# Setup loads put ahead of the first weight slabs, and modulation row products cut into quarters inside the HGRN recurrence

### What does this kernel compute?

```python
def _layer(x, cond, p, lb, rot, s0):
    mod = jax.nn.silu(cond) @ p['ada_w'] + p['ada_b']
    sh1, sc1, g1, sh2, sc2, g2 = jnp.split(mod[:, None, :], 6, axis=-1)
    h = x * (1.0 + sc1) + sh1
    mix, finals = _token_mix(h, p, lb, rot, s0)
    x = _layernorm(ALPHA * x + g1 * mix, p['ln_g'][0], p['ln_b'][0])
    h = x * (1.0 + sc2) + sh2
    ffn = _peer(h, p['peer_wq'], p['peer_subkeys'], p['peer_u'], p['peer_v'])
    x = _layernorm(ALPHA * x + g2 * ffn, p['ln_g'][1], p['ln_b'][1])
    return x, finals

# the HGRN recurrence, one step per chunk of tokens
def step(s, inp):
    qi, ki, vi, gi = inp
    rel = jnp.exp(jnp.where(tri, gi[:, :, :, None, :] - gi[:, :, None, :, :], -jnp.inf))
    attn = jnp.einsum('bhik,bhjk,bhijk->bhij', qi, ki, rel)
    o = (jnp.einsum('bhij,bhjv->bhiv', attn, vi)
         + jnp.einsum('bhck,bhkv->bhcv', qi * jnp.exp(gi), s))
    g_last = gi[:, :, -1:, :]
    s = (s * jnp.exp(g_last[:, :, 0, :, None])
         + jnp.einsum('bhck,bhcv->bhkv', ki * jnp.exp(g_last - gi), vi))
    return s, o
```

### What was edited?

Setup: the masks are loaded right behind the constants on the same semaphore (all engines wait for both), and the two copies of x to scratch go before any slab, with the queue waiting for them. The first two slabs and the early bias rows, which were issued before the masks, are issued after the setup has ended: slab 0 before layer 0's parameters, slab 1 and the bias behind them.

HGRN: a row chunk becomes a generator that stops between its eight products. In place of whole chunks at three points of a turn (after the key-query products, after level 1, after level 3), two products are issued at each of four successive points; points follow each direction's key-query product (0, 1) and each direction's scores (2 to 15), and the chunks start at points 0, 5 and 10. VectorE's sums of the chunks move from behind levels 1, 3, 5 to behind levels 1, 4, 6, and the state update on TensorE from level 5 to level 6.

```diff
         @block.sync
         def _(sp):
+            sp.dma_start(consts[:, :], A["consts"]).then_inc(const_loaded, 16)
+            sp.dma_start(arena[:, MASK_AT:MASK_AT + LEVELS * 2 * P], A["masks"]).then_inc(const_loaded, 16)
+            sp.dma_start(rows[0:8, :], A["c"].rearrange("a (k p) -> (a k) p", p=P)).then_inc(setup_loaded, 16)
...
+            sp.dma_start(x_dram[0:NS], A["x_sample"].rearrange("a (b p) d -> (a b) p d", p=P)).then_inc(copied, 16)
+            sp.dma_start(x_dram[NS:NB], A["x_prompt"].rearrange("a (b p) d -> (a b) p d", p=P)).then_inc(copied, 16)
+            sp.wait_ge(copied, 32)
...
-            def first_slabs():
-
-                load_slab(0, ("row", 0))
-                load_slab(0, ("row", 1))
-                sp.dma_start(EARLY_ROWS, A["ada_b"][bass.ds(0, 1), 0:EARLY * 512].partition_broadcast(GROUPS)
-                             .rearrange("p a n -> p (a n)")).then_inc(early_bias_loaded, 16)
-
-            sp.dma_start(consts[:, :], A["consts"]).then_inc(const_loaded, 16)
...
-            first_slabs()
-            sp.dma_start(arena[:, MASK_AT:MASK_AT + LEVELS * 2 * P], A["masks"]).then_inc(masks_loaded, 16)
-            sp.dma_start(x_dram[0:NS], A["x_sample"].rearrange("a (b p) d -> (a b) p d", p=P)).then_inc(copied, 16)
-            sp.dma_start(x_dram[NS:NB], A["x_prompt"].rearrange("a (b p) d -> (a b) p d", p=P)).then_inc(copied, 16)
@@
+                if l == 0:
+                    load_slab(l, names[0])
                 sp.dma_start(rows[0:60, :], A["dn_conv_w"][bass.ds(l, 1)].rearrange("a k (b p) -> (a k b) p", p=P)).then_inc(params_loaded, 16)
...
                 if l == 0:
-                    sp.wait_ge(copied, 32)
+                    load_slab(l, names[1])
+                    sp.dma_start(EARLY_ROWS, A["ada_b"][bass.ds(0, 1), 0:EARLY * 512].partition_broadcast(GROUPS)
+                                 .rearrange("p a n -> p (a n)")).then_inc(early_bias_loaded, 16)
                 sp.dma_start(X, x_dram.rearrange("b p d -> p b d")).then_inc(x_loaded, 16)
@@
                 for k in range(KC):
                     last = mm(out[0:GROUPS, :], condT[:, GROUPS * k:GROUPS * k + GROUPS], slab_at(l, ("row", i))[:, k, :],
                               start=(k == 0), stop=(k == KC - 1))
+                    if k < KC - 1:
+                        yield
                 last.then_inc(row_product, 1)
@@
-                def late_chunk(n, i):
-
-                    if i < IN_TURN[l][n]:
-                        no = chunk_no(l, n, i)
-                        if i == 2:
-                            pe.wait_ge(row_summed, no - 1)
-                        row_chunk(l, no, ps[(3, 7, 3)[i]])
+                CHUNK_POINTS = (0, 5, 10)
+
+                def late_products(n, running, point):
+
+                    for i in range(IN_TURN[l][n]):
+                        start = CHUNK_POINTS[i]
+                        if point == start:
+                            no = chunk_no(l, n, i)
+                            if i == 2:
+                                pe.wait_ge(row_summed, no - 1)
+                            running.append(row_chunk(l, no, ps[(3, 7, 3)[i]]))
+                        if start <= point < start + 4:
+                            next(running[i], None)
+                            next(running[i], None)
 
                 def hg_turn(n):
+                    running = []
                     for d in DIRS:
...
-                    late_chunk(n, 0)
+                        late_products(n, running, d)
                     for lv in range(LEVELS):
                         for d in DIRS:
...
-                        if lv in (1, 3):
-                            late_chunk(n, 1 if lv == 1 else 2)
+                            late_products(n, running, 2 + 2 * lv + d)
...
-                        if lv == 5:
+                        if lv == 6:
                             pe.wait_ge(row_summed, chunk_no(l, n, IN_TURN[l][n]))
                             for d in DIRS:
                                 w(hg.act, ("khat", d, n))
@@
-            dve.wait_ge(const_loaded, 16)
+            dve.wait_ge(const_loaded, 32)
             setup.dve.begin()
-            dve.wait_ge(masks_loaded, 16)
@@
-                        if lv % 2 == 1 and lv // 2 < IN_TURN[l][n]:
-                            row_sum(l, chunk_no(l, n, lv // 2), ps[(3, 7, 3)[lv // 2]])
+                        for i, after in enumerate((1, 4, 6)):
+                            if lv == after and i < IN_TURN[l][n]:
+                                row_sum(l, chunk_no(l, n, i), ps[(3, 7, 3)[i]])
                     scores(n, LEVELS - 1)
```

More of the change, by code:

```diff
@@ L249, in trunk_program @@
         const_loaded = sem("const_loaded")
-        masks_loaded = sem("masks_loaded")
         setup_loaded = sem("setup_loaded")
@@ L429, in _ @@
         def _(sp):
+            sp.dma_start(consts[:, :], A["consts"]).then_inc(const_loaded, 16)
+            sp.dma_start(arena[:, MASK_AT:MASK_AT + LEVELS * 2 * P], A["masks"]).then_inc(const_loaded, 16)
+            sp.dma_start(rows[0:8, :], A["c"].rearrange("a (k p) -> (a k) p", p=P)).then_inc(setup_loaded, 16)
+            sp.dma_start(rows[8:16, :], A["c_ctx"].rearrange("(k p) -> k p", p=P)).then_inc(setup_loaded, 16)
+            sp.dma_start(rows[16:24, :], A["hg_lb_logits"].rearrange("l (k p) -> (l k) p", p=P)).then_inc(setup_loaded, 16)
+            sp.dma_start(x_dram[0:NS], A["x_sample"].rearrange("a (b p) d -> (a b) p d", p=P)).then_inc(copied, 16)
+            sp.dma_start(x_dram[NS:NB], A["x_prompt"].rearrange("a (b p) d -> (a b) p d", p=P)).then_inc(copied, 16)
+            sp.wait_ge(copied, 32)
             def load_slab(l, name):
@@ L434, in load_slab @@
                 sp.dma_start(slab_at(l, name)[:, 0:kc, :], slab_src(kind, layer)[:, :, col:col + 512]).then_inc(slab_loaded[buf], 16)
-            def first_slabs():
-                load_slab(0, ("row", 0))
-                load_slab(0, ("row", 1))
-                sp.dma_start(EARLY_ROWS, A["ada_b"][bass.ds(0, 1), 0:EARLY * 512].partition_broadcast(GROUPS)
-                             .rearrange("p a n -> p (a n)")).then_inc(early_bias_loaded, 16)
-            sp.dma_start(consts[:, :], A["consts"]).then_inc(const_loaded, 16)
-            sp.dma_start(rows[0:8, :], A["c"].rearrange("a (k p) -> (a k) p", p=P)).then_inc(setup_loaded, 16)
-            sp.dma_start(rows[8:16, :], A["c_ctx"].rearrange("(k p) -> k p", p=P)).then_inc(setup_loaded, 16)
-            sp.dma_start(rows[16:24, :], A["hg_lb_logits"].rearrange("l (k p) -> (l k) p", p=P)).then_inc(setup_loaded, 16)
-            first_slabs()
-            sp.dma_start(arena[:, MASK_AT:MASK_AT + LEVELS * 2 * P], A["masks"]).then_inc(masks_loaded, 16)
-            sp.dma_start(x_dram[0:NS], A["x_sample"].rearrange("a (b p) d -> (a b) p d", p=P)).then_inc(copied, 16)
-            sp.dma_start(x_dram[NS:NB], A["x_prompt"].rearrange("a (b p) d -> (a b) p d", p=P)).then_inc(copied, 16)
             def load_bias(l, i):
@@ L759, in _ @@
             mm = nc.tensor.matmul
-            pe.wait_ge(const_loaded, 16)
+            pe.wait_ge(const_loaded, 32)
             pe.wait_ge(setup_loaded, 48)
@@ L821, in _ @@
                     for i in range(EARLY):
-                        row_chunk(l, i, ps[4 + i])
+                        for _ in row_chunk(l, i, ps[4 + i]):
+                            pass
                 for b in range(NB):
@@ L1268, in _ @@
             fn = nc.scalar.activation
-            act.wait_ge(const_loaded, 16)
+            act.wait_ge(const_loaded, 32)
             setup.act.begin()
@@ L2285, in _ @@
             v_rows = A["peer_v"].rearrange("l e d -> (l e) d")
-            pool.wait_ge(const_loaded, 16)
+            pool.wait_ge(const_loaded, 32)
             for l in range(DEPTH):
```

### Where does the old version spend its time?

One profiled execution on the slowest core, in us unless ns is written; L12 is line 12 of the kernel. 1 busy time (PEld: TensorE's weight loads), 2 busy tenths in 40 slices (PEclk: granted clock), 3 DMA queues, 4 the chain that ended last, 5 costly groups with the idle time before them and its releaser, 6 DMA issues. The chain is left out here.

```text
span 6484.7 us, 52420 instructions
## 1 busy us (share of the span) xinstructions
PE 4550.4 (70%) x17649; PEld 2652.4 (41%) x17649; DVE 4216.9 (65%) x8313; ACT 1185.7 (18%) x2392; POOL 3070.2 (47%) x2828
## 2 busy tenths in 40 slices
PE   6999898998666617080879999889868563453617
PEld 3795544764223203030348946557533321121202
DVE  2561447259778798989435613661887888889783
ACT  1531142110111101010134212420101110110101
POOL 0000013027777777777700000220477677777775
PEclk8999999999888859595979999999989787786859
DMA  4001122469999999999930010225799999999998
GB/s 162 27 1 39 39 68 102 172 227 337 379 351 380 373 413 375 408 396 392 409 118 27 1 52 29 76 72 191 288 362 390 325 391 372 397 376 409 376 413 328
DMA packets 507380, 1628.14 MB, mean 251 GB/s; under 512 B 48337, under 2 KB 60775, under 8 KB 506935
## 3 DMA queue, kind: packets, MB, share of 16 engines
q0 software_dynamic: 368640, 1342.34, 53.5%
q1 hardware_dynamic: 138474, 282.46, 12.2%
HBM read 1605.65 MB, written 21.59 MB: 251 GB/s over the span
## 5 line engine op out<-in xcount | busy, mean ns | idle before, releaser
L1223 PE MATMUL ps<-slab,arena 128*128 128x512 f32 x744 | 355.5, 616 | 669.1 <-DMA slab<-in_peer_v,peer_idxs 665.0
L1223 PE MATMUL ps<-arena 128*128 128x512 f32 x1128 | 531.9, 607 | 74.4 <-DMA arena<-in_peer_v,peer_idxs 54.6
L772 PE MATMUL ps<-hT,slab 128*128 128x512 f32 (+1 forms) x2048 | 565.5, 438 | 6.1 <-DVE arena L1751 6.1
L1223 PE MATMUL ps<-states,arena 128*128 128x512 f32 x792 | 377.8, 618 | 251.7 <-DMA states<-in_peer_v,peer_idxs 177.2
L2367 POOL DMA_INDIRECT arena<-in_peer_u,peer_idxs x400 | 464.6, 1162 | 178.2 <-issue 98.1
L1589 ACT ACTIVATE arena<-consts,arena 128x128 f32<-128x128 f32 x800 | 313.7, 400 | 1256.2 <-PE ps L1223 1251.9
L2213 DVE CUSTOM_DVE_ANT_0 arena<-arena 128x1024 f32<-128x1024 f32 x400 | 493.2, 1240 | 26.6 <-DMA arena<-in_peer_u,peer_idxs 23.8
L1223 PEld LDWEIGHTS ps<-slab,arena 128*128 128x128 f32 x744 | 135.7, 194 | 885.0 <-issue 832.6
L2322 POOL TENSOR_TENSOR slab<-slab,arena 128x256 f32<-128x256 f32 x140 | 163.3, 1189 | 685.0 <-ACT slab L1515 685.0
L1223 PE MATMUL ps<-hT,arena 128*128 128x512 f32 x456 | 219.8, 620 | 380.4 <-DMA hT<-in_peer_v,peer_idxs 378.6
L2367 POOL DMA_INDIRECT states<-in_peer_u,peer_idxs x300 | 352.6, 1175 | 267.9 <-PE ps L1179 150.1
(11 more groups left out here) (316 smaller groups left out, 9153.7 us busy)
## 6 DMA issues: line engine op xcount, KB each, us to landing
slab<-in_w_in SPq DMA_DIRECT2D x50, 2048.0 KB, 7.9
slab<-in_ada_w SPq DMA_DIRECT2D x24, 2048.0 KB, 8.3
arena<-in_w_branch SPq DMA_DIRECT2D x24, 1024.0 KB, 10.7
arena<-mod_scratch SPq DMA_DIRECT2D x36, 512.0 KB, 9.3
slab<-in_w_out SPq DMA_DIRECT2D x8, 2048.0 KB, 12.4
slab<-in_peer_wq SPq DMA_DIRECT2D x6, 2048.0 KB, 19.5
x_scratch<-arena SPq DMA_DIRECT2D x16, 512.0 KB, 5.8
arena<-in_peer_u,peer_idxs POOLq DMA_INDIRECT x400, 7.1
```

The costliest lines, as they stand in the source:

```text
L772: last = mm(bank(i0 + c, part), wt[:, k, c * P:(c + 1) * P], hT[:, k, t0:t0 + tn], start=(k == 0), stop=(k == KC - 1))
L1223: last = mm(ps[4 + half][:, :], diag[i % DIAGS], row(e, 1, j)[:, 512 * half:512 * half + 512], start=(i == 0), stop=(j == PE_SLOTS[-1]))
```

### What were the times without the change?

| what | value |
|---|---|
| median of 3 runs | 6493.66 us (6486.52 to 6497.19) |
| the profiled execution | 6486.52 us, span 6484.7 us |
| TensorE busy | 4550.4 us, 70% |
| VectorE busy | 4216.9 us, 65% |
| GpSimd busy | 3070.2 us, 47% |
| ScalarE busy | 1185.7 us, 18% |
| mean granted TensorE clock | 0.868 of full speed |

### What was expected?

It took the change to act in three stretches running one after another, so that each gain should reach the end: start -4, recurrence -21, three-chunk turns +4, update +3, sum -18 us, or 6476 us; range 6455 to 6500 us.

### What happened to the run time?

Slower: a run takes 0.58% more time than it did.

| | before | after |
|---|---|---|
| median | 6493.66 us (6486.52 to 6499.27, 5 runs) | 6529.18 us (6524.6 to 6541.22, 5 runs) |
| ratio | 1 | 1.0058, 95% interval 1.0044 to 1.0074 |
| store of the four early rows issued at | 62.11 us | 66.25 us |
| HGRN stage, layer 0 | 254.9 us | 267.0 us |
| HGRN stage, layer 1 | 220.5 us | 223.4 us |

A forecast was written before the change was run, and what follows sets the result against it.

The forecast's parts named there:

- way to the other side: HGRN turns: chunks hold the single slab 3 to 4 us longer, +4 us in each of nine turns, about 6525 us; slower 0.13.
- The start: Setup loads: masks and copies in at about 15 us, fourth chunk ends near 56 instead of 61 us; -4 us.
- Two levels run between the quarters of the second chunk, which takes one level, 3 us, out of VectorE's wait in each of seven turns: HGRN turns: levels 2 and 3 between chunk 1's quarters save about 3 us of VectorE's wait per turn; -21 us.
- The second chunk starts only when its slab is there, at about the same time: HGRN turns: chunk 1's start barely moves, as chunk 0 ends later and one level fewer lies between; no separate size.
- The three-chunk turns: HGRN turns of three chunks: slab held two levels more, longer chunk-and-load cycles; +2 us each, +4 us.
- The update at level 6: HGRN state update after level 6 instead of 5: under 1 us a turn over ten turns; +3 us.

### Why was the prediction wrong?

It forecast 6476 us, 18 us faster, in a range of 6455 to 6500 us; the kernel took 6529.18 us, ratio 1.0058 (1.0044 to 1.0074).

The main cause is the cutting of each late row chunk into four pieces that alternate with score products on TensorE, while all chunks share one slab buffer. With everything of the change's turns kept but the chunks left uncut, the two HGRN stages took 454.4 us together and the kernel 6477.29 us (ratio to before 0.9982, 0.9964 to 1.0001); with the quarters the stages took 491.6 us and the kernel 6526.61 us (1.0044, 1.002 to 1.0068). So the quarters cost 37 us of stage time, 21 us in the two turns of three chunks and 16 us in the seven of two. Three executions with unchanged turns gave 467.0 to 475.4 us, mean 471.2 us: by these traces the rest of the new turns gained about 17 us, and the quarters turned that into a loss of 20 us.

Between the uncut chunks and the quarters TensorE's waits for slabs rose by 21.0 us (44.4 to 65.4 us), its busy time by 19.7 us (381.9 to 401.6 us), and its waits for VectorE fell by 2.9 us. The forecast's way to the other side, that the chunks hold the single slab longer and TensorE then waits in front of the next load, is the first of these, over half of the 37 us; of the busy time the forecast named the lower clock there, and the alternation nowhere.

Step by step:

- *The start, forecast at -4 us: measured +4 us, wrong in sign.* The early slabs did land in time and TensorE began 2.8 us earlier (26.99 us instead of 29.76 us). But SyncE's queue issues in order: the second slab and the bias took 6 us to issue and the six state loads 13 us, where they had taken 10 us, so the third slab was asked for at 39.31 us although the first chunk had been done since 35.5 us. It was used at 49.37 us, after a wait of 7.06 us, and the last two chunks ran at a granted clock of 0.64 on average (48 to 56 us), between the two levels of 1.2 and 2.4 GHz, where the clock was 1.00 before. With the state loads put behind the third and fourth slab, the early rows left at 62.02 us instead of 66.67 us, level with the kernel before. The forecast named this reload and sized it as 56 us for the end of the fourth chunk; it was 65.4 us.
- *"Two levels run between the quarters of the second chunk, which takes one level, 3 us, out of VectorE's wait in each of seven turns", -21 us: not there, and the largest miss.* Those seven turns, of two chunks each, took 329.5 us together against 320.8 us, 8.7 us more; single ones came out between 2.2 us shorter and 3.4 us longer. In the third turn of layer 0 the one wait of 9.2 us around the second chunk became one of 5.8 us, which holds the wait for the slab, and three of 2.2, 1.2 and 2.2 us, one behind each later piece: 11.3 us together. From the second chunk's first product to the end of the turn the seven turns took 26.1 us on average, against 25.8 us before. VectorE's waits for score products in layer 0's whole stage rose from 76.8 to 83.0 us. A piece doesn't fill a gap if VectorE needs the very product behind it.
- *"The second chunk starts only when its slab is there, at about the same time": right for the turns of two chunks, not in the first turn.* In the seven turns of two chunks it started 21.0 us after the turn's first product on average, against 20.1 us before; but the first piece of the turn now started about 1.2 us after that product where the whole chunk had mostly started 4.8 us after it, and with the chunks uncut in the new turns the second started at 18.7 us. A load takes about 8 us from the release of the buffer to the first product that uses it (8.1 us before and 8.1 us after in the first turn). In the first turn of layer 0 a whole first chunk held the buffer 7.0 us and ended 9.0 us after the turn's first product; in quarters it held it 12.5 us and ended 13.5 us after it, because its third and fourth piece stood behind score products, the first of which waited 1.81 us for operands from VectorE. The second chunk then held the buffer 13.3 us instead of 9.5 us.
- *The three-chunk turns, forecast at +2 us each: under-sized.* They took 62.2 and 61.3 us against 54.4 and 59.2 us before, 9.9 us more, and against 51.6 and 54.2 us uncut with the rest of the change. Each of their three chunks waits for the one before it to be done and for a load, so that longer holds add up.
- *The alternation was not in the sum at all.* With only an eighth of each late slab loaded, quarters still took 11.7 us more than the kernel before's whole chunks, and TensorE was busy 376.4 instead of 364.2 us for the same 2160 products at a clock no lower: 0.20 us for each of 60 more cuts. Those 12 us are a third of the 37 us at most. The stages didn't take them cut by cut: 11.5 of the 11.7 us lie in the first turns of the two layers. The rest of the 19.7 us of busy time goes with the granted clock, 0.90 in layer 0's stage with quarters and 0.94 uncut, though no run sets the clock apart. The uncut chunks with the later sums were not run with loads of an eighth.
- *The update at level 6, forecast at +3 us: wrong in sign, by its one trace.* Alone it made the stages 461.7 us together, where three executions of unchanged turns gave 467.0 to 475.4 us; the whole kernel's ratio of 0.9991 (0.9978 to 1.0004) doesn't tell it from no change. At level 5 the update's 1.95 us stands in front of the last score products, and VectorE waited 1.95 us for them; at level 6 it runs beneath VectorE's last merges.

A cut is not bad in itself. In halves, four products at each of two successive points, the stages took 452.8 us, as good as uncut, although most chunks held the buffer longer (8.2 to 11.1 us instead of 7.0 to 9.9 us). Their first chunk was over 9.4 us after the turn's first product, ahead of every score product, and the second started at 17.0 to 18.8 us; in quarters the first was over at 12.7 to 15.2 us and the second started at 20.4 to 23.0 us. What seems to hurt is a piece of the first chunk behind a product that waits for another engine. Quarters with all of the first chunk ahead of the score products were not run, so this is not told apart from the number of pieces. The halves' time of 6453.05 us is that of one run, with expert stages 20 us shorter than in the profiled execution of the uncut chunks.

The Trainium skill, "PSUM — Partial Sum Buffer", section "Engine vs sequencer instructions", says that matmuls start and complete in program order; the traces agree, as every piece of a chunk stands still with the score product ahead of it (1.81 us at the first). The Trainium skill's first page, "Trainium Kernel Development and Optimization", asks under "Best Practices" for double buffers to overlap DMA with compute; no run here gave the late slabs a second buffer; with the single one TensorE waited 27 to 43 us for them in layer 0's stage, and not at all with whole chunks and loads of an eighth.

What stays open: the stages and the start account for 19 us of the change's 35.5 us in its own two traces (15.0 and 4.1 us), and for 23 us against the mean of three executions with unchanged turns. The interval of the ratio begins at 28.6 us. The rest must lie in other stages, or in how far a trace stands from its kernel's median; layer 0's expert stage alone varied by 35 us between the ten profiled executions, and no run ties it to the change.

### What carries over to other kernels?

By these traces, work that is woven into an in-order engine to fill its gaps should release what it holds before the first instruction that waits for another engine; count how long a single buffer is held, add the load behind it, and compare that sum, times the uses, with the length of the loop. Before moving a load ahead, read which issues then stand between it and the next load that a free buffer is waiting for. And when a loop is cut finer, price each alternation from a trace: here 0.2 us of TensorE's time.

### What did the runs show that I had not expected?

- Alternating between products of two columns of weights (128x512) and score products (128x128) costs TensorE 0.20 us for each extra cut: 376.4 against 364.2 us busy at a granted clock of 0.96 to 1.00. In those two runs the stages lengthened in the first turn of each layer alone.
- Halves cost the stages nothing against uncut chunks (452.8 and 454.4 us, one trace each), quarters 37 us.
- Stages that no edit touches differ between executions by more than the effects looked for: layer 0's expert stage took 1636 to 1671 us, the HGRN stages with unchanged turns 467.0 to 475.4 us together.
